# A hybrid retention/SSM block with SwiGLU: one low-part conversion behind the loop's sums, the first SiLU earlier, four overlaid arrays at another place

**Trace summary.** How to read it: one execution, slowest core, us unless ns; L and a number is a source line. 1 busy time by engine, 2 the same in 40 slices (tenths; PEclk the granted TensorE clock), 3 DMA queues, 4 the chain that set the end, 5 groups by cost and what they waited for, 6 DMA issues and landing times.

```text
span 1085.5 us, 15707 instructions
## 1 busy us (share of the span) xinstructions
PE 1072.8 (99%) x5356; PEld 885.1 (82%) x5356; DVE 978.1 (90%) x1086; ACT 612.3 (56%) x758; POOL 190.5 (18%) x322
## 2 busy tenths in 40 slices
PE   9999999999999999999999999999999999999997
PEld 7878778888988888878888888888888888888876
DVE  7999998754885698999999999999999999999997
ACT  7569544445753565655556455565646465555644
POOL 7130134320100320302030302103030300303010
PEclk9999999999999999999999999999999999999999
DMA  9884588865665677757675666757575765767563
GB/s 360 288 235 142 175 238 252 247 212 155 214 209 183 193 231 230 229 177 235 212 226 196 216 214 191 229 197 232 199 221 198 224 215 178 234 212 227 196 217 116
DMA packets 123802, 232.18 MB, mean 214 GB/s; under 512 B 12016, under 2 KB 19568, under 8 KB 123120
## 3 DMA queue, kind: packets, MB, share of 16 engines
q1 hardware_dynamic: 113392, 215.10, 61.5%
q0 software_dynamic: 9952, 15.62, 5.4%
q10 hardware_dynamic: 416, 0.92, 0.2%
HBM read 218.09 MB, written 5.11 MB: 206 GB/s over the span
## 4 chain that ended last, share of the span: by engine, by line
PE 73%; DVE 17%; issue 4%; DMA 3%; ACT 2%; SPq 0%; DVEq 0%; POOL 0%; POOLq 0%; ACTq 0%
PE ps L1808 29%; PE ps L1772 28%; PE ps L1799 3%; PE ps L1792 3%; PE ps L1796 3%; DVE w_lo L956 3%; DVE w_lo L962 3%; DMA raw<-in_w_in 2%; DVE mix_lo L1344 2%; DVE mix L1333 1%; DMA raw<-in_w_up 1%; DVE mix L1336 1%; PE ps L2118 1%; PE ps L2119 1%; PE ps L2120 1%
## 5 line engine op out<-in xcount | busy, mean ns | idle before, releaser
L565 ACT ACTIVATE w_hi<-raw 128x1024 fp32r<-128x1024 f32 (+1 forms) x166 | 150.1, 928 | 159.0 <-PE ps L1808 82.3
L559 ACT ACTIVATE w_hi<-raw 128x1024 fp32r<-128x1024 f32 x135 | 142.8, 1060 | 156.0 <-DMA raw<-in_w_in 50.5
L956 DVE TENSOR_TENSOR w_lo<-raw,w_hi 128x1024 fp32r<-128x1024 f32 x136 | 163.9, 1220 | 61.4 <-ACT w_hi L559 60.5
L439 POOL DMA_DIRECT2D ff_moved<-ff_turned x184 | 96.9, 535 | 595.6 <-DVE ff_turned L1387 538.0
L962 DVE TENSOR_TENSOR w_lo<-raw,w_hi 128x1024 fp32r<-128x1024 f32 (+1 forms) x166 | 171.0, 1055 | 4.2 <-ACT w_hi L565 4.1
L574 ACT ACTIVATE mix_hi<-mix 128x1024 fp32r<-128x1024 f32 x100 | 103.8, 1056 | 23.0 <-DVE mix L1333 12.7
L1344 DVE TENSOR_TENSOR mix_lo<-mix,mix_hi 128x2048 fp32r<-128x2048 f32 x50 | 114.2, 2284 | 0.0
L565 ACT ACTIVATE w_hi<-raw_more 128x1024 fp32r<-128x1024 f32 x82 | 84.3, 1052 | 35.1 <-PE ps L1808 18.3
L962 DVE TENSOR_TENSOR w_lo<-raw_more,w_hi 128x1024 fp32r<-128x1024 f32 x82 | 97.4, 1218 | 1.9 <-ACT w_hi L565 1.9
L1772 PE MATMUL ps<-w_hi,ffT_hi 128*128 128x512 f32 x320 | 86.7, 393 | 1.3 <-DVE x L1402 1.2
L1772 PE MATMUL ps<-w_hi,ffT_lo 128*128 128x512 f32 x320 | 85.6, 389 | 0.0
(11 more groups left out here) (376 smaller groups left out, 2280.0 us busy)
## 6 DMA issues: line engine op xcount, KB each, us to landing
raw<-in_w_in SPq DMA_DIRECT2D x79, 512.0 KB, 5.5
raw<-in_w_gate SPq DMA_DIRECT2D x68, 512.0 KB, 3.9
raw<-in_w_up SPq DMA_DIRECT2D x68, 512.0 KB, 4.6
raw<-in_w_down SPq DMA_DIRECT2D x46, 512.0 KB, 4.4
raw_more<-in_w_down SPq DMA_DIRECT2D x42, 512.0 KB, 4.2
raw<-in_w_out SPq DMA_DIRECT2D x32, 512.0 KB, 4.2
raw_more<-in_w_gate SPq DMA_DIRECT2D x20, 512.0 KB, 4.4
raw_more<-in_w_up SPq DMA_DIRECT2D x20, 512.0 KB, 5.2
```

Source lines behind the costliest of these rows:

```text
L439: eng.dma_start(moved[32 * b:32 * b + 32, :, a].rearrange("p t k j -> p t (k j)"), turned[32 * a:32 * a + 32, b].rearrange("p t k j -> p t ...
L559: nc.scalar.activation(w_hi[:, n % SPL], raw[:, n % RAW], ACT.Copy).then_inc(S["high_done"], 1)
L565: nc.scalar.activation(w_hi[:, c % SPL, at], raw_of(c)[:, at], ACT.Copy).then_inc(S["high_done"], 1)
L956: tt(w_lo[:, n % SPL], raw[:, n % RAW], w_hi[:, n % SPL].bitcast(F32), ALU.subtract).then_inc(S["low_done"], 1)
```

**Starting point.**

- median of 3 runs: 1087.28 us (1087.16 to 1087.98)
- profiled execution: 1087.28 us, its span 1085.5 us
- granted TensorE clock, mean: 0.998
- TensorE busy: 1072.8 us (99%)
- VectorE busy: 978.1 us (90%)
- ScalarE busy: 612.3 us (56%)
- GpSimd busy: 190.5 us (18%)
- moved by DMA: 232.18 MB, mean 214 GB/s

**Computes.**

```python
D_FF = 5632
    h = rmsnorm(x, norm_mix_g[l])
    proj = h @ w_in[l]
...
    x = x + mix @ w_out[l]
    h = rmsnorm(x, norm_ffn_g[l])
    x = x + (jax.nn.silu(h @ w_gate[l]) * (h @ w_up[l])) @ w_down[l]
return rmsnorm(x, norm_final_g)
```

**Patch.** Three things change. In each turn of the loop VectorE writes the low part of chunk `d + 2` (18) after `first_sums` and `last_sums` instead of before them. ScalarE takes the first SiLU (of the group outside the loop) ahead of the high part of chunk `FFN0 + GRP + 4` instead of behind that of `FFN0 + GRP + 6`. The overlay of `wbT`, `cl_extra`, `dec`, `sT`, `sB_hi` and `sB_lo` is allocated behind the two overlays that followed it (and behind `to_128`), so that its arrays and those in between get other addresses.

```diff
--- before.py
+++ after.py
@@ -214,16 +214,6 @@
         v, sg, uT, x_tok, g_final, mix_lo = (m[k] for k in ("v", "sg", "uT", "x_tok", "g_final", "mix_lo"))
         cos, sin, y1 = (cosA, m["cosB"]), (sinA, m["sinB"]), m["y1"]
         m = overlay(
-            [("wbT", [P, 2, BG, P], F32)],
-            [("cl_extra", [P, BG, LOC + 1, CH], F32)],
-            [("dec", [P, 2, SEEN], F32), ("sT", [P, 2, SEEN], F32)],
-            [("sB_hi", [P, 2, 4, P], F32R), ("sB_lo", [P, 2, 4, P], F32R)],
-        )
-        for part, x in enumerate((m["sB_hi"], m["sB_lo"])):
-            s_mixed[part] += [x[:, i] for i in range(2)]
-        wbT, dec, sT = (m[k] for k in ("wbT", "dec", "sT"))
-        cl_extra = m["cl_extra"][:]
-        m = overlay(
             [("below_cl_room", [P, VEC_COLS], F32), ("cl", [P, CBUF, BG, LOC + 1, CH], F32), ("k_tab", [P, TBUF, BG, P], F32),
              ("decays", [P, HALF, NCH], F32)],
             [("below_below_wb_t_room", [P, VEC_COLS], F32), ("below_wb_t", [P, BG, LOC + 1, CH], F32), ("wb_t", [P, BG, LOC, CH], F32), ("above_wb_t", [P, P], F32),
@@ -256,9 +246,18 @@
         b_im, b_re, c_tab, pr, pi = (m[k] for k in ("b_im", "b_re", "c", "pr", "pi"))
         qs, qr, rot, zT, sqT, y1T, x_gain = (m[k] for k in ("qs", "qr", "rot", "zT", "sqT", "y1T", "x_gain"))
         sb("to_128", [P, 16])
+        m = overlay(
+            [("wbT", [P, 2, BG, P], F32)],
+            [("cl_extra", [P, BG, LOC + 1, CH], F32)],
+            [("dec", [P, 2, SEEN], F32), ("sT", [P, 2, SEEN], F32)],
+            [("sB_hi", [P, 2, 4, P], F32R), ("sB_lo", [P, 2, 4, P], F32R)],
+        )
+        for part, x in enumerate((m["sB_hi"], m["sB_lo"])):
+            s_mixed[part] += [x[:, i] for i in range(2)]
         for part in range(2):
             s_mixed[part].append(s_last[part][:])
-        cl_slots = [cl[:, i] for i in range(CBUF)] + [cl_extra]
+        wbT, dec, sT = (m[k] for k in ("wbT", "dec", "sT"))
+        cl_slots = [cl[:, i] for i in range(CBUF)] + [m["cl_extra"][:]]
         m = overlay([("cl_t", [P, BG, LOC + 1, CH], F32), ("kst", [P, 2, 2, KPAD * CH], F32)],
                     [("raw_more", [P, 2, CK], F32)])
         cl_t, kst = m["cl_t"], m["kst"]
@@ -887,10 +886,9 @@
                                      ).then_inc(S["ffT_hi_ready"], 1)
 
             act.wait_ge(S["rstd_ffn_ready"], 1)
+            silu_first()
             for n in range(FFN0 + GRP + 4, LOOP0):
                 high(n)
-                if n == FFN0 + GRP + 6:
-                    silu_first()
                 for c in range(4):
                     if n == COMBO_AT[c] + 2:
                         combo_high(c)
@@ -1512,9 +1510,9 @@
                 loop_low(d, j)
                 ffT_low(j + 1)
                 loop_low(d + 1, j)
-                loop_low(d + 2, j)
                 first_sums(j)
                 last_sums(j)
+                loop_low(d + 2, j)
                 loop_low(d + 3, j)
                 ff(j + 2)
                 if last:
```

**Outcome.** New time over old: 1.0076, so slower.

| | before | after |
|---|---|---|
| median | 1087.22 us (1087.11 to 1087.98, 6 runs) | 1095.41 us (1094.53 to 1096.65, 6 runs) |
| ratio of after to before | | 1.0076, 95% interval 1.0062 to 1.0089 |
| profiled execution, its span | 1087.28, 1085.5 us | 1094.16, 1092.2 us |
| granted TensorE clock | 0.998 | 0.999 |
| one turn of the loop, mean of eight | 62.01 us | 62.71 us |

The change made the kernel 8.2 us slower, 0.76%. The turns are taken from the trace, from the start of one matmul to the start of the same one a turn later. The eight turns behind the first lost 0.70 us each, 5.6 us; the first lost 1.15 us, and the spans differ by 6.7 us, so hardly anything was lost elsewhere in the profiled executions.

A forecast was written before the change was run, and what follows sets the result against it. The prediction took the feed-forward loop to decide, with TensorE busy in all of each 62.0 us turn. It added 2.7 us for ten turns and 0 for moved arrays to 1087.3, giving 1090.0 us, range 1086.3 to 1092.5.

The forecast's parts named there:

- The order of VectorE in the loop: Feed-forward loop: sums ahead of chunk 18's low part, net per turn 0.5 - 0.24, near 0.27 us slower.
- VectorE's wait for it: Loop turn: SiLU starts a microsecond earlier, so VectorE's wait of 0.27 us for it goes.
- the new wait: Loop, chunk 18: low part ends at 790.79, wanted at 790.41; TensorE waits 0.4 us, perhaps 0.2 more.
- The old wait of the weight loader for VectorE's column add: Loop: TensorE's only repeated wait, about 0.24 us per turn, should vanish with TensorE later.
- ten turns: Loop: net loss near 0.27 us per turn makes 2.7 us in ten turns.
- Its way to a faster kernel: Loop: chunk 18's low part lands just in time, only the old wait vanishes, 1085.3 us; chance of faster 0.07.
- addresses and no work: 0: Moved overlay: the arrays change addresses and no work, so they cost 0.
- TensorE should not wait: Ahead of the loop: early SiLU makes low parts some 2.5 us later, but the chunk is wanted only at 422.76.
- VectorE might enter the loop 0.5 us later: Loop entry after the early SiLU: VectorE may come 0.5 us later; nothing added to the sum.

**Why the prediction was wrong.**

The forecast was 1090.0 us with a range to 1092.5; the median is 1095.41 us, 8.2 us slower than before. The direction was right, and one mechanism of three. The loss is made of three causes: the later low part of chunk 18 (3.4 us), arrays moved to an address at which TensorE's matmuls are slower (2.7 us), and the early SiLU (1.8 us). Each is shown by a run that makes that part of the change alone or takes it back.

**The order of VectorE in the loop: right in its mechanism, too small in its sum.** The prediction said that VectorE's sums can't start before TensorE's last mixed product and take 4.37 us, that the low part of weight chunk 18, now behind them, comes some 0.4 to 0.6 us too late, and that TensorE waits for it. It did: the chunk ran 0.53 us late in each turn. The SiLU started 0.76 us earlier, counted from the start of chunk 16, and VectorE's wait for it went, as forecast. The mis-sized term is what was set against the new wait. The old wait of the weight loader for VectorE's column add, 0.24 us per turn, was counted as a gain of 0.24. But the 273 matmuls of a turn at 226.7 ns take 61.89 us and the turn took 62.01, so that wait cost the multiplications 0.12 us, no more. A weight load starts some 0.2 us ahead of its matmul (784.75 and 784.97 before, at chunk 16), so the loader's idle time reached the multiplier only in part. With the order changed alone, a turn took 62.42 us, 0.41 more and not 0.27, and the kernel 3.4 us more (2.3 to 4.5). The prediction multiplied by ten turns; the loss stood in the eight behind the first, 3.3 us. Its way to a faster kernel had the same flaw and a slip: with only the old wait gone it gave 1085.3 us, where ten times 0.24 makes 1084.9, 0.22% faster and not within 0.2%, and ten times the 0.12 measured makes 1086.1.

**The moved arrays: "addresses and no work: 0". This step failed, and it is 2.7 of the 8.2 us.** The move put `sB_hi` and `sB_lo`, which TensorE loads as weights of 512 bytes per partition, at an offset of 256 bytes past a multiple of 512; before, they lay at 128, as all other arrays that TensorE reads in the loop do. At 256, matmuls of the two units (pairs of weight chunks) that use them start 232 ns apart in place of 226.7, with no wait in the trace, 0.28 us per turn. With the whole change kept and these arrays shifted by 384 bytes, so that the offset is 128 again, the kernel took 1092.71 in place of 1095.41 us and the turn 62.42 in place of 62.71; against the kernel before beside each, that is 5.2 in place of 8.2 us. With the kernel before and these arrays shifted by 128 bytes (a small array moved so that the others kept their offsets), the time rose from 1087.1 to 1088.7 us. So the offset is the cause, not the far place, the neighbours or the new order. Moved alone the arrays cost 0.18 us per turn and 1.6 us, on top of the new order 0.29 and 2.7: where VectorE was the late one, slower matmuls partly replace a wait; where TensorE already waits at chunk 18 by a chain that starts at its own last mixed product, nothing covers them. The Trainium skill, "SBUF — State Buffer", section "Operand start alignment", asks that an operand start at a multiple of its element size and calls this a matter "about legality, not speed". Every offset here is such a multiple, and the runs show that speed differs between them (232.0 and 226.7 ns).

**The SiLU ahead of the loop: "TensorE should not wait". This step failed too.** The prediction checked one chunk ahead of the loop, found it in time, and noted that VectorE might enter the loop 0.5 us later, at no cost. The load of the SiLU's table (1.28 us) and the activations held back the next high part from 415.4 to 417.8 us; the low part, the weight and activation sums and the conversions behind them all slipped, and VectorE came into the loop 1.0 us late. There it is busy in 61.0 of 62.0 us and can't catch up at once, so TensorE waited in the first turn. With the early SiLU alone the kernel took 1.8 us more (0.5 to 2.6). Its profiled execution, the fastest of ten, shows 0.7 us of that, all in the first turn (63.84 in place of 63.16 us); where the rest lies stays open. With all three parts the first turn was 1.15 us longer. The Trainium skill, "ScalarE: Activation LUTs", section "What ACT_TABLE_LOAD costs", gives about 1283 ns for the load and about 1380 ns for a drain with it. The trace agrees with the load (1283 ns); for such a drain there is no room in it, since ScalarE's work before the load ends at 415.30, the load starts at 415.31 and ends at 416.60, and the activations start at 416.61.

**The sum.** Order alone 3.4, early SiLU alone 1.8, moved arrays on top of the other two 2.7, in all 7.9 of 8.2 us. The first two make 5.2, as much as the kernel with all three parts and the old offset lost. The one cause that the prediction priced makes 3.4 of it, against 2.7 forecast; the other two were put at 0.

Putting the low part of chunk 18 between the two sums took TensorE's wait before that chunk away altogether, and the kernel still took 1088.8 against 1087.1 us, with VectorE idle 0.33 us in each turn until the last mixed product was there. The old order filled that gap with the conversion of chunk 18, so starting the sums first won nothing.

**What to carry to other kernels.**

When a saturated engine has work that must wait for another engine's last result, put a piece of free work in front of it; moving that piece behind makes idle time first and a late buffer after. A change of the order in which arrays are allocated is a change of the kernel: write down the start offset of each array that TensorE loads as weights, before and after, and compare the median of its matmuls by tile. Delay ahead of the loop, in which VectorE has 1.6% of slack, was paid in the loop, so follow the whole chain into it and not only the next chunk.

**What the runs showed of the hardware.**

The weight arrays' offset changes the speed of matmuls: 128x128 float32r weights (512 bytes per partition) starting 256 bytes past a multiple of 512 gave 232 ns from start to start (medians 395 and 404 ns), 128 bytes past one gave 226.7 ns (389 ns), at two places of the partition each. Matmuls of the same unit whose weights lie elsewhere and stand between those are slowed as well, which is counted in the 232 ns: those of `mix_hi` by `h2B_hi` took 397 to 398 ns in place of 389. Offsets of 0 and 384 bytes, moving operands and other widths weren't tried, and why 256 is slower than 128 stays open.
